# Prompt and sample as two streams: rows tile by tile in 64x64 matmul tiles, each GLA mixer beside the other stream's rows

### Which function is being tuned?

```python
def peer(xm, wq, k1, k2, u_tab, v_tab):
    q = (xt @ wq).reshape(T, PEER_HEADS, 2, PEER_HALF)      # 8 heads
    s1, s2 = q[:, :, 0] . k1, q[:, :, 1] . k2               # 128 keys each
    v1, i1 = lax.top_k(s1, 16); v2, i2 = lax.top_k(s2, 16)
    sc, pos = lax.top_k(v1[..., :, None] + v2[..., None, :], 16)
    eid  = (i1 * 128 + i2)[pos]
    gate = jax.nn.softmax(sc)
    act  = gelu(einsum('td,thkd->thk', x, u_tab[eid]))
    return einsum('thk,thkd->td', gate * act, v_tab[eid])

for l in range(2):
    hp, hs = pre_mod(xp, ...), pre_mod(xs, ...)
    op, os_ = rglru(hp), rglru(hs)      if l == 0 else gla(hp), gla_grid(hs)
    xp, xs = xp + mod_p[2] * op, xs + mod_s[2] * os_
    xp = xp + mod_p[5] * peer(pre_mod(xp, ...))
    xs = xs + mod_s[5] * peer(pre_mod(xs, ...))
```

### What does the change do?

Blocks go tile by tile: all 8 heads of the prompt's tile, then of the two sample tiles, then the same in the second layer, as one loop of 384 pairs of rows. Everything else (queries, scores, choosing, norms, the GLA mixer) is cut into pieces, and a plan says after which pair each engine does which piece. The prompt's GLA stands beside the sample's rows of the first layer, the sample's GLA beside the prompt's rows of the second. The mixer works head by head, once for each stream, and loads its weights each time; the second layer's query weights are loaded once for each stream as well.

A diagonal matrix becomes 128x64 (two stacked 64x64 diagonals). Two rows at once go through TensorE, each in two tiles of 64x64: row `i` writes its sums to the partitions from 64`i`, and the two halves of the tokens write to two accumulators, which a product with two stacked identities adds up and turns. Four banks hold the accumulators, four the side pieces. The ring has 11 buffers instead of 16, GELU and weights are made for 4 rows instead of 8, and the choice of a block stands in three pieces about 10, 8 and 6 pairs ahead.

```diff
-RS, DS = 16, 8
-PARTS = (range(0, 8), range(8, 16))
+RS, DS = 11, 8
+PAIRS = TOPK // 2
+def gla_head(plan, z, h, b):
+    plan.put("pe", b, "la", z, h)
+    plan.put("act", b + 1, "la", z, h)
+    plan.put("pe", b, "qk", z, h, 0)
+    plan.put("pe", b + 1, "qk", z, h, 1)
+    plan.put("act", b + 2, "qk", z, h)
+    plan.put("dve", b + 4, "decay", z, h)
+    plan.put("act", b + 3, "exps", z, h)
...
+    plan.put("dve", b + 6, "products", z, h)
+    plan.put("pe", b + 6, "turn_k", z, h)
+    plan.put("pe", b + 6, "att", z, h)
+    plan.put("pe", b + 7, "update", z, h)
+    plan.put("dve", b + 10, "states", z, h)
+    plan.put("pe", b + 9, "out", z, h)
...
+    for h in range(HEADS):
+        gla_head(p, 0, h, s + 10 + 14 * h)
...
+    for g in range(3, BLOCKS):
+        if g not in (4 * PH, 4 * PH + 1):
+            select(p, g, 8 * g - 10, 8 * g - 8, 8 * g - 6, 8 * g - 5)
...
+    s = 3 * W
+    p.put("act", s, "drain", 2, 0)
+    p.put("pe", s + 1, "turn_sum", 2, 0)
+    p.put("dve", s + 3, "residual", 2, 0)
...
+    for h in range(HEADS):
+        gla_head(p, 1, h, s + 6 + 10 * h)
+    for n in range(C):
+        p.put("pe", s + 48 + n, "gla_out", 1, n)
...
+    for t in (1, 2):
+        norm(p, t, 3, s + 57, s + 57, s + 58, s + 60, s + 59)
+    queries(p, 1, 1, 0, s + 61, s + 61, s + 61, 0)
+    p.put("pe", s + 61, "tokens", 1, 1)
+    p.put("act", s + 61, "tokens", 1, 1)
+    select(p, 4 * PH, s + 63, s + 63, s + 63, s + 63)
...
         @block.gpsimd
+            for g in range(BLOCKS):
+                pool.wait_ge(sem("idx_ready"), g + 1)
+                for j in range(TOPK):
+                    n = g * TOPK + j
+                    if n >= RS:
+                        pool.wait_ge(row_free, 4 * ((n - RS) // 2 + 1))
+                    pool.indirect_dma_start(row[n % RS], None, rows_of, ...)
...
         @block.scalar
+                    if pair % 2 == 0:
+                        act.wait_ge(u_used, g * TOPK + j + 4)
+                        act.activation(gelu[q][:, j:j + 4], dots[q][:, j:j + 4], ACT.Gelu_apprx_tanh
+                                       ).then_inc(sem("gelu_ready"), 1)
+                        act.wait_ge(sem("w_ready"), pair // 2 + 1)
+                    if pair * 2 >= DS:
+                        act.wait_ge(row_free, 4 * (pair - DS // 2 + 1))
+                    for i in (j, j + 1):
+                        act.activation(diag[i % DS][:, :], ident2[:, :], ACT.Copy, scale=wts[q][:, i:i + 1]
+                                       ).then_inc(sem("diag_ready"), 1)
+                    side(pair)
...
         @block.tensor
-                        for half in range(2):
-                            mm = pe.matmul(acc[t][:, half * 512:(half + 1) * 512], diag[j % DS][:, :],
-                                           row[n % RS][:, D + half * 512:D + (half + 1) * 512], start=False, stop=True,
-                                           skip_group_check=True)
-                        mm.then_inc(row_free, 1)
+            for pair in range(BLOCKS * PAIRS):
+                side(pair)
+                n = 2 * pair
+                for i in (n, n + 1):
+                    pe.wait_ge(row_in[i % RS], 16 * (i // RS + 1))
+                pe.wait_ge(sem("diag_ready"), n + 2)
...
+                for half in range(2):
+                    cc = slice(half * 512, (half + 1) * 512)
+                    for i in range(2):
+                        for a in range(2):
+                            r = slice(a * CH, (a + 1) * CH)
+                            m = n + i
+                            mm = pe.matmul(acc[a][i * CH:(i + 1) * CH, cc], diag[m % TOPK % DS][r, :],
+                                           row[m % RS][r, D + half * 512:D + (half + 1) * 512], start=first,
+                                           stop=True, skip_group_check=True)
+                            if half == 1:
+                                mm.then_inc(row_free, 1)
...
         @block.vector
+            for g in range(BLOCKS):
+                for pair in range(g * PAIRS, (g + 1) * PAIRS):
+                    for i in (j, j + 1):
+                        dve.wait_ge(row_in[n % RS], 16 * (n // RS + 1))
+                        dve.scalar_tensor_tensor(row[n % RS][:, 0:D], ..., accum_out=dots[i2][:, i:i + 1])
+                    side(pair)
+                    if pair % 2:
+                        dve.wait_ge(sem("gelu_ready"), pair // 2 + 1)
+                        dve.tensor_tensor(wts[i2][:, p], gelu[i2][:, p], ex[q][:, p], ALU.mult
+                                          ).then_inc(sem("w_ready"), 1)
```

More of the change, by code:

```diff
@@ L31 @@
 CH = 64
-NCH = T // CH
 RANK = 16
@@ new lines, with __init__, put, at @@
+ITEMS = [("wq", 0, 1, h) for h in range(PH)]
+for _z in range(2):
+    for _h in range(HEADS):
+        ITEMS += [("gla_qk", _z, _h), ("gla_v", _z, _h), ("gla_g", _z, _h)]
+    ITEMS += [("gla_out", _z, j) for j in range(4)]
+    ITEMS += [("wq", 1, _z, h) for h in range(PH)]
+ITEM = {item: k for k, item in enumerate(ITEMS)}
+class Plan:
+    def __init__(self):
+        self.of = {e: {} for e in ("pe", "act", "dve")}
+    def put(self, engine, pair, *piece):
+        self.of[engine].setdefault(pair, []).append(piece)
+    def at(self, engine, pair):
+        return self.of[engine].get(pair, ())
@@ new lines, in queries, with select @@
+def queries(plan, layer, z, h, first, second, scores, act=1):
+    for half, at in enumerate((first, second)):
+        plan.put("pe", at, "query", layer, z, h, half)
+    plan.put("act", second + act if second >= 0 else second, "query", layer, z, h)
+    plan.put("pe", scores, "score", layer, z, h)
+    plan.put("act", scores + act if scores >= 0 else scores, "score", layer, z, h)
+def select(plan, g, a, b, c, exps):
+    plan.put("dve", a, "select_rows", g)
+    plan.put("dve", b, "select_cand", g)
+    plan.put("dve", c, "select_ids", g)
+    plan.put("act", exps, "exps_of", g)
@@ new lines, with opened @@
+PLAN = make_plan()
+def opened(name, *a):
+    if name in ("query", "qk"):
+        return [(name,) + a[:-1]] if a[-1] == 0 else []
+    if name in ("v", "g"):
+        z, h, t = a
+        return [(name, z, h)] if t == 0 else []
+    if name == "gla_out":
+        z, n = a
+        return [(name, z, n // 2)] if n % 2 == 0 else []
+    if name in ("tokens", "turn_sum"):
+        return [(name,) + a + (i,) for i in range(2)]
+    if name == "update":
+        return [(name,) + a + (i,) for i in range(2 * (1 + a[0]))]
+    return [(name,) + a]
@@ new lines @@
+UNITS = ([[(0, 0), (1, 0)], [(0, 1), (1, 1)]], [[(0, 0), (0, 2)], [(0, 1), (1, 3)], [(1, 2)], [(1, 1)]])
+TAKEN = ([(0, 0), (0, 1), (1, 1), (1, 0)], [(0, 0), (0, 1), (1, 3), (1, 2), (0, 2), (1, 1)])
+FILL = {}
+QUERIES = []
+for _s in range(-1, BLOCKS * PAIRS + 1):
+    for _piece in PLAN.at("pe", _s):
+        for _key in opened(*_piece):
+            FILL[_key] = (4 + len(FILL) % 4, len(FILL) // 4)
+            if _key[0] == "query":
+                QUERIES.append(_key)
+IN_BANK = {place: key for key, place in FILL.items()}
@@ new lines, in release @@
+def release(name, *a):
+    if name == "query":
+        return "q_ev", QUERIES.index((name,) + a) + 1
+    if name == "score":
+        layer, z, h = a
+        return f"score_ev{z}", PH * layer + h + 1
+    if name == "tokens":
+        t, layer, i = a
+        return f"xt_ev{t}", 2 * layer + i + 1
+    if name == "turn_sum":
+        t, layer, i = a
+        return f"residual{t}", 2 * layer + i + 1
+    if name == "sums":
+        return f"sd{a[0]}", a[1] - 1
+    if name == "z":
+        return f"z{a[0]}", 1
+    if name == "update":
+        z, h, i = a
+        return f"state{z}", len(TAKEN[z]) * h + 1 + max(TAKEN[z].index(u) for u in UNITS[z][i])
+    signal = {"la": "la_ev", "qk": "qk", "v": "v", "g": "g", "turn_k": "kst", "att": "att_ev", "out": "outs",
+              "turn_o": "oT", "gla_out": "attended"}[name]
+    return f"{signal}{a[0]}", a[1] + 1
@@ L174, in build @@
[L174 to L181, removed]
@@ L247, in stream @@
-            def stream(first, end):
-                for k in range(first, end):
[L250 to L262, removed]
@@ new lines, in weights @@
+            def weights(first, end):
+                for k in range(first, end):
+                    kind = ITEMS[k]
+                    if kind[0] == "wq":
+                        src = peer_wq[kind[1], kind[3]]
+                    elif kind[0] == "gla_out":
+                        src = gla_w_out[kind[2]]
+                    else:
+                        src = gla_w_in[3 * kind[2] + ("gla_qk", "gla_v", "gla_g").index(kind[0])]
+                    if k == 1:
+                        wait_used(LAST_IN[3])
+                    if k >= 2:
+                        name, i, *at = ITEMS[k - 2]
+                        wait_filled(sp, *(("query", i, *at) if name == "wq" else (name[4:] if name != "gla_out" else
+                                                                                  name, i, *at)))
```

(197 more changed lines are left out.)

1207 lines of the change are left out of this document (589 added, 618 removed).

### What does the profiler show before the change?

How to read it: one execution, slowest core, us unless ns; L and a number is a source line. 1 busy time by engine, 2 the same in 40 slices (tenths; PEclk the granted TensorE clock), 3 DMA queues, 4 the chain that set the end, 5 groups by cost and what they waited for, 6 DMA issues and landing times.

```text
span 2590.5 us, 19999 instructions
## 1 busy us (share of the span) xinstructions
PE 2152.3 (83%) x6324; PEld 1055.0 (41%) x6324; DVE 1540.1 (59%) x3799; ACT 604.6 (23%) x1427; POOL 895.0 (35%) x775
## 2 busy tenths in 40 slices
PE   5999878797979788877899998797978788888777
PEld 2555533343434333433357655343434343334233
DVE  2234666766666676666432435766666666666754
ACT  2261321222212122221242112221212222212222
POOL 0000343444444444454100004444444444454441
PEclk8999888998989898998989997898989898999989
DMA  7883699999999999999612107999999999999994
GB/s 288 324 324 131 258 422 421 421 421 421 421 421 419 421 421 417 406 421 421 276 67 97 62 37 311 422 421 422 421 421 421 421 412 422 414 420 395 422 421 196
DMA packets 132438, 913.21 MB, mean 353 GB/s; under 512 B 18640, under 2 KB 21072, under 8 KB 21744
## 3 DMA queue, kind: packets, MB, share of 16 engines
q0 software_dynamic: 110592, 805.36, 74.9%
q1 hardware_dynamic: 15408, 101.20, 10.1%
q10 hardware_dynamic: 6336, 5.39, 0.7%
HBM read 909.26 MB, written 2.63 MB: 352 GB/s over the span
## 4 chain that ended last, share of the span: by engine, by line
PE 53%; DMA 31%; DVE 6%; issue 4%; POOL 2%; ACT 2%; ACTq 1%; SPq 0%; DVEq 0%; POOLq 0%
PE psum L711 33%; DMA slab<-in_peer_uv,idx 23%; PE psum L637 9%; DMA arena<-in_peer_uv,idx 7%; PE psum L675 4%; PE psum L813 2%; POOL arena L308 1%; PE psum L602 1%; DVE slab L1071 1%; POOL slab L308 1%; PE psum L624 1%; PE psum L891 1%; ACT diag L454 1%; DMA slab<-in_ada_w 1%; PE psum L752 1%
## 5 line engine op out<-in xcount | busy, mean ns | idle before, releaser
L711 PE MATMUL psum<-arena,diag 128*128 128x512 f32 x2304 | 1109.4, 642 | 360.4 <-ACT diag L454 360.4
L308 POOL DMA_INDIRECT arena<-in_peer_uv,idx x576 | 681.8, 1184 | 1553.4 <-PE psum L711 902.8
L1071 DVE SCALAR_TENSOR_TENSOR arena<-arena,xtok 128x1024 f32<-128x1024 f32 x576 | 688.9, 1223 | 314.0 <-DMA arena<-in_peer_uv,idx 312.1
L711 PEld LDWEIGHTS psum<-arena,diag 128*128 128x128 f32 x2304 | 467.4, 207 | 990.5 <-issue 990.5
L1071 DVE SCALAR_TENSOR_TENSOR slab<-slab,xtok 128x1024 f32<-128x1024 f32 x192 | 235.6, 1227 | 245.3 <-DMA slab<-in_peer_uv,idx 245.3
L711 PE MATMUL psum<-slab,diag 128*128 128x512 f32 x768 | 337.4, 592 | 0.0
L445 ACT ACTIVATE gelu<-dots 128x8 f32<-128x8 f32 (+1 forms) x98 | 20.4, 209 | 1102.1 <-DVE slab L1071 672.8
L454 ACT ACTIVATE diag<-ident,wts 128x128 f32<-128x128 f32 x768 | 234.9, 388 | 98.3 <-DVE wts L1085 98.0
L308 POOL DMA_INDIRECT slab<-in_peer_uv,idx x192 | 209.2, 1089 | 88.3 <-PE psum L711 59.2
L637 PE MATMUL psum<-arena,slab 128*128 128x384 f32 x672 | 227.4, 498 | 10.3 <-DVE arena L1134 6.4
L711 PEld LDWEIGHTS psum<-slab,diag 128*128 128x128 f32 x768 | 145.9, 190 | 183.7 <-issue 183.7
(11 more groups left out here) (219 smaller groups left out, 1444.9 us busy)
## 6 DMA issues: line engine op xcount, KB each, us to landing
slab<-in_ada_w SPq DMA_DIRECT2D x33, 1024.0 KB, 8.9
area<-in_peer_wq SPq DMA_DIRECT2D x16, 1024.0 KB, 9.1
slab<-in_gla_w_in SPq DMA_DIRECT2D x12, 1024.0 KB, 4.8
arena<-in_peer_uv,idx POOLq DMA_INDIRECT x576, 17.0
keys<-in_ada_w SPq DMA_DIRECT2D x8, 1024.0 KB, 8.0
area<-in_ada_w SPq DMA_DIRECT2D x7, 1024.0 KB, 6.9
slab<-in_rg_w_in SPq DMA_DIRECT2D x5, 1024.0 KB, 11.0
slab<-in_rg_w_out SPq DMA_DIRECT2D x4, 1024.0 KB, 7.9
```

The lines of the kernel that those rows point to most:

```text
L308: pool.indirect_dma_start(row[n % RS], None, rows_of, bass.IndirectOffsetOnAxis(ap=rows[:, j:j + 1], axis=0)).then_inc(row_in[n % RS], 16)
L711: mm = pe.matmul(acc[t][:, half * 512:(half + 1) * 512], diag[j % DS][:, :], row[n % RS][:, D + half * 512:D + (half + 1) * 512], start=Fa ...
L1071: dve.scalar_tensor_tensor(row[n % RS][:, 0:D], row[n % RS][:, 0:D], 1.0, xtok[:, t * D:(t + 1) * D], ALU.mult, ALU.mult, accum_out=dots[t ...
```

### How long did it take before?

| what | value |
|---|---|
| time, median of 3 runs | 2596.4 us (2588.72 to 2597.01) |
| span of the profiled execution | 2590.5 us |
| busy: TensorE matmul / VectorE / ScalarE / GpSimd | 83% / 59% / 23% / 35% |
| DMA moved | 913.21 MB, mean 353 GB/s |
| gathers (software queue) | 805.36 MB, 768 of them |
| chain that ended last, by engine | PE 53%, DMA 31%, DVE 6%, issue 4% |

### Did it help?

Change in run time: -5.8%.

The kernel after takes 2446.59 us (median of 4 runs, 2435.63 to 2452.58) against 2596.7 us (also of 4 runs): a ratio of 0.942, 95% interval 0.940 to 0.945. The profiled execution has a span of 2442.8 us against 2590.5, 147.7 us less.

A forecast was written before the change was run, and what follows sets the result against it. The prediction took the DMA engines to bound the rows: traffic at 421 GB/s ending at 2339 us, plus 25 us for the end, 30 for one hole and 50 for stalls, given as 2445 us, range 2370 to 2550.

The forecast's parts named there:

- The rows are bound by the DMA engines.: Expert row stages: DMA engines set the pace, share 1.01 at 421 GB/s, TensorE busy 67 us of 80.
- Rows and weights are 866 MB, 2057 us, from the first gather at 282 us.: After the first gather: about 866 MB at 421 GB/s take 2057 us, so from 282 us this ends at 2339.
- 61 MB beside the gathers: After the first gather: traffic added to the 805.36 MB of gathers, for a total of about 866 MB.
- 25 us for the end: End of the kernel: 25 us added to the DMA time, with one tile there instead of three.
- 30 us for the hole at the sample's second routing: Prompt's last row pairs, where the sample's second routing is placed: 30 us for the one hole the plan leaves.
- 50 us for stalls, from side pieces in the rows' order and a ring of 11: Row loop: 50 us of stalls, with side pieces in its own order and 11 rows buffered instead of 16.
- TensorE has room, and tiles, two at once, halve the row matmuls: Row matmuls on TensorE: two of 0.43 us per row, about 1320 us for 3072, halved by tiles running two at once.
- the prediction's 1320 us: TensorE: about 1320 us for the 3072 row matmuls in their old form, by their spacing in the profile.
- The tight place is the sample's mixer beside 64 pairs: Sample's mixer: the tight place, standing beside only 64 pairs; VectorE takes the mixer's 98 us besides rows.
- the sum of 2445 us: Whole kernel: DMA traffic ending at 2339 us, plus 25 for the end, 30 for the hole, 50 for stalls.
- The prediction's way to a slower kernel: Row loop: waits in side pieces empty the short ring, 3.0 us per row instead of 2.5, about 2640 us; slower 0.09.

### Why the prediction held

The main cause of the outcome is that the GLA mixers and the second layer's routing no longer stop the gathers. Before, GpSimd waited 322 us at the border of the layers for an index list while the DMA engines stood at a share of 0.20; after, the gathers cross that border without a wait for one. Unused DMA time after the first gather fell from 302 us, 250 of them at that border, to 92 us, against 55 us of added traffic. That this is the cause and not the cheaper matmuls is shown by two runs: with the prompt's mixer alone taken out from beside the rows the kernel took 2573.05 us instead of 2446.59, with one wait of 165 us for an index list; with the row matmuls alone put back to the old form it still took 2478.52 us, against 2596.7 before the change. The sample's mixer was not uncovered by itself.

Step by step:

- *The rows are bound by the DMA engines.* It held. After the first gather nearly every stretch runs at about 421 GB/s, and leaving out 25 MB of weights, with every instruction kept, brought 45 us by the medians, 36.5 of them between first and last gather. It did not hold whole beside the sample's mixer: of the 60 us that 25 MB take at 421 GB/s some 24 did not come, and in that stretch the lighter kernel's rate fell to 382 GB/s, which left 20 us more of DMA time unused. The Trainium skill, in DMA: Bandwidth & Descriptors, "Where 436 GB/s comes from", has a fabric ceiling of 435 GB/s and about 358 GB/s as one core's half of its HBM stack. The one core that ran here held 421, so the trace goes with the ceiling and not with the lower figure.
- *Rows and weights are 866 MB, 2057 us, from the first gather at 282 us.* Measured 868 MB, 2062 us, from 288.8. (The prediction took 61 MB beside the gathers without working them out; measured are 63.)
- *25 us for the end.* This term was too small, and no measured number stood behind it. In the last 42.8 us the DMA engines moved 90 GB/s, which leaves 42.8 x (1 - 90/421) = 34 us unused; before it was 54.5 us at 154 GB/s, 35 us. One tile instead of three did not lessen the unused time: the last gather, issued at 2400.85 us, lands at 2414.1, the work of the last four rows takes until 2421.7, and 21 us more go to a chain of short steps (drain, turn, residual, squares, sums, root, scaling, store), each waiting for the one before.
- *30 us for the hole at the sample's second routing.* GpSimd waited 28.4 us there. Two 20 us windows around it ran at 190 and 192 GB/s, 22 us of DMA time.
- *50 us for stalls, from side pieces in the rows' order and a ring of 11.* The size was too large, and the reason was half wrong for the largest part. 92 - 34 - 22 leaves 36 us. Some 15 us of that are one dent at 400 to 440 us (windows at 196 and 337 GB/s), and this was SyncE waiting for the mixer's constants ahead of query weights: with the constants set 17 pairs earlier the dent was gone and the kernel took 2426.76 us. So a side piece's place in the rows' order did cost time, but through the queue of the weights; the ring stayed at 11 there and the stretch ran at 421 GB/s. About 12 us more are the dents beside the sample's mixer, from 1380 to 1660 us. Whether a longer ring would take those away was not tried. Another 4 us are a dent at 1020 to 1040 us (331 GB/s), and this one fits the prediction's reason: GpSimd waits there 10.4 and 8.5 us for buffers whose row matmuls stand behind a tile's drain and turn. Some 3 us go to the first gathers.
- *TensorE has room, and tiles, two at once, halve the row matmuls.* Room and halving held: four 64x64 instructions (four at once, not two) start in 0.43 us, and a row takes 0.86 us instead of 1.72. The Trainium skill's TensorEngine Tiling (Array Packing), under "Key Properties", says that different tiles can load weights and multiply in parallel, and the trace agrees with those 0.43 us. (The prediction gave a row two matmuls of 0.43 us. The trace has two instructions for each of these matmul calls, so four for a row, 1.72 us; the prediction's 1320 us are right, as they were summed from all 3072 instructions.) What the tiles bring to the time is little: 32 us by the medians. By the traces 41 us lie between first and last gather, 26 of them in the one stretch beside the sample's mixer, where the old form kept TensorE busy 381 of 399 us.
- *The tight place is the sample's mixer beside 64 pairs.* It held: this is the stretch where the lighter weights left the DMA engines partly unused, and the one that the old matmuls lengthened most.

That the sum of 2445 us (its terms add up to 2444) came out within 2 us of the median is luck. Against the profiled span of 2442.8 us the misses cancel: first gather and traffic 12 us and the end 9 us too low, the hole 8 us and the stalls 14 us too high.

The prediction's way to a slower kernel, a ring that empties again and again so that a row takes 3.0 us, did not come: in the last 649 us, rows nearly alone, 255 gathers went out at 2.55 us each, with query weights between them.

### What carries over to other kernels?

When one resource sets the pace in two stages and stands idle in the stage between, look for a part of the input that does not depend on the rest, split it off, and let its middle stage run beside the other part's heavy stage; price it by the traffic that the split repeats (55 us here) against the idle time (250 us between the two stages here), not by busy shares. A cheaper instruction on an engine with room is worth only what the fullest stretch makes of it: 32 us of a possible 660 (768 rows at 0.86 us saved). In a hand-made plan, follow the queue that feeds the weights too: one early wait in it, for something needed much later, cost 13 us of the time from first to last gather (20 us by the medians).

### What was not expected of the hardware?

The cheaper row matmuls ran partly at half the clock. In the rows after the sample's mixer (649 and 651 us long) the granted clock was 0.79 with the tiles and 0.94 with the old 128x128 matmuls put back, and TensorE's busy time fell only from 536 to 404 us though the row's work is halved. The rows come in groups of four; with the tiles TensorE mostly stands still for 3.3 to 5 us between groups, and most groups begin at a granted clock of 0.50 (1.2 GHz, four tile instructions in 0.86 us) and end at 2.4 GHz (0.43 us). It cost nothing here, as the two stretches lasted the same, both at a DMA share of 1.01, but an estimate from the full-clock pace would have been too low. The Trainium skill tells in TensorE: Matmul & The Clock Gate, "Part 1: The HAM clock gate", of a gate that lets through half of the clock's pulses when the engine has not been busy, which agrees with these two levels.
